# Output weight rows 12 to 15 loaded after the convolution's results are in place, and the first output tile run row by row over four banks

**Trace summary.** One profiled execution on the slowest core, in us unless ns is written; L12 is line 12 of the kernel. 1 busy time (PEld: TensorE's weight loads), 2 busy tenths in 40 slices (PEclk: granted clock), 3 DMA queues, 4 the chain that ended last, 5 costly groups with the idle time before them and its releaser, 6 DMA issues.

```text
span 1345.6 us, 20102 instructions; the slowest of 8 cores (1335.0 to 1345.6 us)
## 1 busy us (share of the span) xinstructions
PE 1161.5 (86%) x7152; PEld 641.0 (48%) x7152; DVE 546.5 (41%) x1055; ACT 425.9 (32%) x791; POOL 347.5 (26%) x333
## 2 busy tenths in 40 slices
PE   1989999999986666547999999999999999659896
PEld 1544444445543333313444666666666666434342
DVE  1323333000006666615667122322233224459996
ACT  1311111121136656601222212222222222356764
POOL 1211111000012222210000034533443355414564
PEclk9989999999995555578999999999999999869999
DMA  9795322464019200077441859975676466671333
GB/s 124 114 158 81 52 37 47 66 105 63 1 15 153 37 1 1 1 192 144 157 156 69 136 92 140 142 138 85 101 120 105 87 109 120 122 202 69 132 102 156
DMA packets 104141, 132.36 MB, mean 98 GB/s; under 512 B 6414, under 2 KB 93070, under 8 KB 98990
## 3 DMA queue, kind: packets, MB, share of 16 engines
q0 software_dynamic: 66288, 69.54, 36.8%
q1 hardware_dynamic: 37756, 61.54, 15.2%
HBM read 172.03 MB, written 29.70 MB: 150 GB/s over the span
## 4 chain that ended last, share of the span: by engine, by line
PE 67%; DVE 13%; DMA 8%; issue 7%; ACT 4%; DVEq 0%; POOL 0%; ACTq 0%; SPq 0%; POOLq 0%
PE psA L519 23%; PE pg L662 9%; PE pa L662 9%; PE pC L645 9%; PE pb L662 9%; PE pc L674 5%; DVE rD L1010 5%; DMA W4c<-waout 2%; DVE Dsb L1005 2%; PE pE L730 2%; DMA cs<-cst 2%; DMA xb<-xcat 2%; DMA W<-wina 2%; DVE zt L1110 1%; DVE x32e L917 1%
## 5 line engine op out<-in xcount | busy, mean ns | idle before, releaser
L519 PE MATMUL psA<-W,B 128*128 128x512 bf16 x896 | 205.5, 390 | 1.1 <-DMA W<-wina 1.1
L519 PEld LDWEIGHTS psA<-W,B 128*128 128x128 bf16 x896 | 89.1, 101 | 108.2 <-issue 12.5
L1208 POOL TENSOR_TENSOR E<-cmask,wpolys 128x1152 bf16<-128x1152 bf16 x64 | 133.7, 2120 | 0.4
L519 PE MATMUL psA<-B,W 128*128 128x512 bf16 (+1 forms) x768 | 125.0, 326 | 1.8 <-DVE t L989 1.8
L662 PE MATMUL pa<-x1T,cw 128*128 128x368 bf16 (+1 forms) x768 | 125.8, 316 | 0.4 <-issue 0.4
L662 PE MATMUL pb<-x1T,cw 128*128 128x368 bf16 (+1 forms) x768 | 125.8, 316 | 0.0
L662 PE MATMUL pg<-x1T,cw 128*128 128x368 bf16 (+1 forms) x768 | 125.8, 316 | 0.0
L730 PE MATMUL pE<-Wk,G 128*128 128x512 bf16 x512 | 113.2, 383 | 3.9 <-DVE x32e L917 2.2
L645 PE MATMUL pC<-W,B 128*128 128x512 bf16 x432 | 96.2, 383 | 2.5 <-POOL B L1190 2.5
L662 PEld LDWEIGHTS pa<-x1T,cw 128*128 128x128 bf16 x768 | 74.5, 97 | 42.8 <-issue 0.9
L662 PEld LDWEIGHTS pb<-x1T,cw 128*128 128x128 bf16 x768 | 74.7, 97 | 42.2
(11 more groups left out here) (135 smaller groups left out, 1490.6 us busy)
## 6 DMA issues: line engine op xcount, KB each, us to landing
cw<-cwin POOLq DMA_DIRECT2D x16, 1536.0 KB, 16.0
W<-wina POOLq DMA_DIRECT2D x10, 2048.0 KB, 19.2
x32c<-xcat SPq DMA_DIRECT2D x9, 1024.0 KB, 5.1
x1s<-x32c SPq DMA_DIRECT2D x9, 1024.0 KB, 4.4
x32e<-x1s SPq DMA_DIRECT2D x8, 1024.0 KB, 4.8
y_p<-x32e SPq DMA_DIRECT2D x8, 1024.0 KB, 3.9
W<-waout POOLq DMA_DIRECT2D x3, 2048.0 KB, 30.6
xb<-xcat POOLq DMA_DIRECT2D x10, 512.0 KB, 7.2
```

What stands on the lines that cost most here:

```text
L519: ins = pe.matmul(psA[g % 3][:, 0:cols], lhsT=lhsT(kk), rhs=rhs(kk), start=(kk == 0), stop=(kk == 15))
L1208: pool.tensor_tensor(out=E4[k % NE][:], in0=cmask[:].unsqueeze(1).broadcast_to([128, 36, 32]), in1=wpoly[:, k, :].unsqueeze(2).broadcast_t ...
```

**Starting point.**

| | us |
|---|---|
| median of 3 runs | 1351.01 |
| lowest and highest run | 1347.56 and 1444.66 |
| profiled execution, its own time | 1346.66 |
| profiled execution, span of the slowest core | 1345.6 |
| TensorE busy in the span | 1161.5 (86%) |
| VectorE busy in the span | 546.5 (41%) |
| output matmuls (L730), busy | 113.2 |

**Computes.**

```
def conv_tail(u_padded, g, w_dw, b_dw, ln_g, ln_b, w_out):
    c = conv_general_dilated(u_padded, w_dw, ...)      # depthwise, width 31
    c = layer_norm(c + b_dw, ln_g, ln_b)
    return (silu(c) * silu(g)) @ w_out                 # 2048 x 2048

x <- layer_norm(ALPHA * x + y)                         # post-normalisation of the layer
```

**Modification.** The last two weight loads (rows 12-13 and 14-15) now wait, on GpSimd, until all 32 loads of each parity into `Cn` have landed. The first tile is multiplied with the row in the outer loop and the four banks in the inner one, so that a row is needed later; each bank is complete only at the end of the tile. The other tiles are as before, but wait for the whole gated tile at once.

```diff
+            def h_tile(kk):
+                if tile is None:
+                    return hs[:, kk, :]
+                s, half = tile
+                return G4[:, kk, s, 8 + 128 * half:136 + 128 * half]
+
+            if n == 0:
+
+                for kk in range(16):
+                    if kk in (0, 6, 9, 12, 14):
+                        pe.wait_ge(co_ld[(0, 6, 9, 12, 14).index(kk)], 16)
+                    if kk % 4 == 0:
+                        pe.wait_ge(h_pool, kk // 4 + 1)
+                    for cg in range(4):
+                        ins = pe.matmul(pE[cg][:], lhsT=h_tile(kk), rhs=Wk[kk][:, cg * 512:(cg + 1) * 512],
+                                        start=(kk == 0), stop=(kk == 15))
+                        if kk == 15:
+                            ins.then_inc(ye_pe, 1)
+                continue
+            pe.wait_ge(h_pool, 4 * n + 4)
             for cg in range(4):
-                if n >= 1:
-                    pe.wait_ge(ze_dve, 4 * (n - 1) + cg + 1)
+                pe.wait_ge(ze_dve, 4 * (n - 1) + cg + 1)
                 for kk in range(16):
-                    if n == 0 and cg == 0 and kk in (0, 6, 9, 12, 14):
-                        pe.wait_ge(co_ld[(0, 6, 9, 12, 14).index(kk)], 16)
-                    if cg == 0 and kk % 4 == 0:
-                        pe.wait_ge(h_pool, 4 * n + (kk // 4 + 1 if tile is not None else 4))
...
         pool.wait_ge(g_pe, 48)
         load_cout(2, Wk9[:, 0:3, :], 9, 12)
+        for i in range(2):
+            pool.wait_ge(c_ld[i], 512)
         load_cout(3, Wk9[:, 3:5, :], 12, 14)
         load_cout(4, Wk9[:, 5:7, :], 14, 16)
```

More of the change, by code:

```diff
@@ L716, in tensor_engine @@
             m = 32 if tile is None else 128
+            def h_tile(kk):
[16 more added lines that the diff above has]
+            pe.wait_ge(h_pool, 4 * n + 4)
             for cg in range(4):
-                if n >= 1:
-                    pe.wait_ge(ze_dve, 4 * (n - 1) + cg + 1)
+                pe.wait_ge(ze_dve, 4 * (n - 1) + cg + 1)
                 for kk in range(16):
-                    if n == 0 and cg == 0 and kk in (0, 6, 9, 12, 14):
-                        pe.wait_ge(co_ld[(0, 6, 9, 12, 14).index(kk)], 16)
-                    if cg == 0 and kk % 4 == 0:
-                        pe.wait_ge(h_pool, 4 * n + (kk // 4 + 1 if tile is not None else 4))
[L725 to L730, removed]
+                    ins = pe.matmul(pE[cg][0:m, :], lhsT=h_tile(kk), rhs=Wk[kk][:, cg * 512:(cg + 1) * 512],
                                     start=(kk == 0), stop=(kk == 15))
```

**Estimate beforehand.** The prediction took the hand-over from convolution to output projection as the chain: 3.1 us earlier, less some 0.6 us given back in the first tile, 2.5 us of gain from 1348.8 us, so 1346 us, range 1339 to 1353 us.

**Effect.** About level: a run takes 0.26% less time than it did.

The kernel takes 1345.16 us (median of 7 runs) against 1349.14 us before (median of 7); the ratio is 0.9974 with a 95% interval of 0.9964 to 0.9984, that is 2.2 to 4.9 us faster. The forecast was 1346 us.

A forecast was written before the change was run, and what follows sets the result against it.

The forecast's parts named there:

- The last stores land some 10 us earlier: Hand-over from convolution to output projection: with loads two and three out, the last four stores, taking 13.72 us, land 10 us earlier.
- Only VectorE's 3.06 us of idle time is on the path: Before the first tile's fourth scaling quarter: VectorE is busy until 1190.5 us, so everything behind moves up by 3.1 us.
- The stretch up to the statistics stays slow: Before the last stores: the first weight load stays, and with it the slow stretch up to about 1175 us.
- The held loads arrive just in time for the first tile: First output tile: held loads, issued near 1186 us, land until about 1211; TensorE reaches row 12 only near 1212.
- the estimate of 25 us for the later one: Held weight loads: 12.4 us alone, perhaps 25 us beside the tail's own loads.
- gives back 0.6 us: End of first tile: TensorE's four banks done at 1215.8 us, VectorE there at 1214.8; some 0.6 us given back.
- its sum of 2.5 us: Whole kernel: everything behind the scaling moves up 3.1 us, the first tile gives back some 0.6; 2.5 us of gain.
- The strongest fear: First tile: the tail's loads hold weights back until 1223 us, TensorE stalls some 9 us, time ends 6 us later, near 1355.

**Why the prediction was right, and what its sum left out.**

The main cause of the gain: before, three weight loads ran beside the stores and loads that bring the convolution's last results into place. With the last two of them held, the median store took 3.7 us instead of 13.1 us on the same core, VectorE's last quarter of scaling no longer waited (3.06 us of idle time before, none after), and TensorE's output matmuls began 5.4 us earlier on the mean of eight cores, counted from the end of the last projection. With the hold alone they began just as early (38.38 us after that point, against 38.96 in the changed kernel); with the row order and no hold they began when they did before (44.12 against 44.38 us). With all three loads held, the median store took 2.7 us (on another core). The kernel went from 1349.14 to 1345.16 us, ratio 0.9974 (0.9964 to 0.9984).

Step by step, as the forecast of 1346 us had it:

1. The last stores land some 10 us earlier once two loads are out of their way. Right: from their issue to that of the loads back passed 3.7 us instead of 14.2 us, on the mean of the eight cores.
2. Only VectorE's 3.06 us of idle time is on the path, because the first three quarters of scaling keep VectorE busy. The mechanism was right, and the size that of one core: over the eight cores the idle time was 2.48 to 4.70 us, and the stretch from the first to the fourth quarter became 3.7 us shorter.
3. The stretch up to the statistics stays slow, because the first load stays. This term was mis-sized: it became 1.6 us shorter (17.55 to 15.93 us). The kernels with the two loads held have 15.4 to 15.9 us there; the changed kernel without the hold has 17.11 us. So the later loads seem to weigh on this stretch too, though they are issued behind the first in one queue and land after it; how they do it stays open, and single cores of one kernel differ by up to 4.4 us here. With the first load held as well, it fell to 10.67 us: most of what is slow there is indeed the first load's.
4. The held loads arrive just in time for the first tile, which now asks for their rows last. Right, and the estimate of 25 us for the later one was close: on the same core it landed 24.4 us after its issue, and the first tile's 64 matmuls ran in 15.48 us without a wait. With the hold and the old bank order TensorE waited 5.09 us there on one core, and the stretch from the first addition to the end grew by 4.15 us on the mean. That the row order lets the hold pay is shown by this.
5. Row by row, all four banks are done only at the end of the first tile, which gives back 0.6 us. Right: from TensorE's start to the first addition passed 15.03 instead of 14.54 us, 0.5 us more.
6. Left out: the change also makes the other tiles wait for their whole gated input, all four quarters of GpSimd's product with the gate, before TensorE begins. The forecast named no cost for it, although the diff showed it. It cost 2.05 us, at the last two tiles. With the quarter waits put back the stretch from the first addition to the end was 123.76 us, exactly as before the change, against 125.81 us.

So the path and the direction of the forecast were right, but that its sum of 2.5 us came so near the measured gain (2.9 us on the cores' timelines, 2.2 to 4.9 us in the times) was luck: two errors cancelled, some 2.3 us more gain up to TensorE's start (5.4 against 3.1) and 2.05 us lost in the tail. The range of 1339 to 1353 us was wide enough to hold the time before as well.

Why the wait costs only at the last two tiles can be read from one more row of the changed kernel's core 3, at the third tile:

```profile
1229.18 13.97 PE L740 MATMUL pE<-Wk,G 128*128 128x512 bf16 x64 [2.00 <-POOL G L1272]
```

TensorE idles 2.00 us here, more than at either of the last tiles, and nothing is lost: from the first tile's first addition to the eighth tile's, VectorE needs 97.6 us in both kernels (97.62 before, 97.64 after). Up to there VectorE sets the pace. In the last two tiles it has no further tile to scale, TensorE's matmuls set the end, and each late start is paid in full.

The strongest fear, that the held weights come so late that the end moves out by 6 us, did not come true with two loads held. It did in part with three: TensorE's start was 6.2 us earlier still, and the waits for the last rows took all of it back.

**What to carry to other kernels.**

A bulk load that is issued early "because its memory is free" can stand in the way of small transfers that the next stage waits for; look for a small transfer whose time from issue to landing is several times its usual one, and hold the load only as far as its consumer's order allows, for what is held longer comes back as a wait at the consumer. Read such a cost on all cores, not on the slowest one. And look at each wait that a rewrite makes coarser: where another engine sets the pace it is free, and in the last tiles it is paid in full.

**What the runs showed of the hardware beyond that.**

With all three loads held, TensorE's granted clock fell after the longer of its two waits for weights. Windows of core 2, TensorE alone: stretch, its length, busy time (matmuls), granted clock, DMA share, GB/s.

```profile
1204.50:1206.50 2.00, 1.89 (x8) 1.00 1.07 233
1206.50:1211.20 4.70, 0.00 (x0) 0.91 0.37 85
1211.20:1214.80 3.60, 3.55 (x9) 0.50 0.82 282
```

Eight matmuls took 1.89 us at the granted clock 1.00 (the 2.4 GHz level) and, behind 4.79 us of idle time, eight took 3.57 us at 0.50 (1.2 GHz). This wait in the middle of a tile thus cost some 1.7 us more than its length. Behind the shorter wait, 2.49 us, the clock had stayed at 1.00.

A GpSimd addition also held up a VectorE pass at the end of the changed kernel. Timeline of core 3, the last but one tile and, for comparison, the last:

```profile
1317.73 4.51 POOL L1281 TENSOR_TENSOR x32e<-x32e,lnBe 128x2048 f32<-128x2048 f32 x1 [0.74 <-ACT x32e L913]
...
1318.74 5.65 DVE L937 SCALAR_TENSOR_TENSOR x32e<-x32e,mve,lnGe 128x2048 f32<-128x2048 f32 x1
...
1333.30 2.35 DVE L937 SCALAR_TENSOR_TENSOR x32e<-x32e,mve,lnGe 128x2048 f32<-128x2048 f32 x1
```

VectorE's pass of 2048 columns takes 5.65 us beside GpSimd's addition and 2.35 us alone. It ends 2.15 us after the addition does, about one such pass later. The Trainium skill, page "SBUF — State Buffer", section "Terms", says that the two engines share a port pair that one instruction holds to its end while the other waits; the 2.15 us after the addition's end agree to within 0.2 us of the pass alone. It cost nothing here, since TensorE's last tile set the end.
